# State space layer: skew of 16 steps, and copies and low parts moved between ScalarE, VectorE and GpSimd

## What was changed

- The second half runs 16 steps behind the first instead of 20.
- Input copies 6 and 7 of 32 are made by VectorE; ScalarE's count `bu_cp` skips them (`on_act` maps a copy's number to the count to wait for).
- Turned copies 8 to 14 of the second half of the steps are on VectorE and copy 15 on ScalarE; before, 8 to 11 were on ScalarE and 12 to 15 on VectorE.
- ScalarE rounds all four quarters of the GLU's first weights ahead of the second gelu; before, three ahead and one behind.
- GpSimd's low parts of activation tiles 0 to 6 wait for VectorE's turned copies; tiles 7 to 15 are made by VectorE instead of GpSimd.
- In `bands` (small preparations inside the earlier feed-forward) two semaphores are replaced by VectorE waiting for each own instruction.

```diff
--- before.py
+++ after.py
@@ -205,7 +205,15 @@
     m = [ctx.enter_context(nc.psum_tensor(f"m{n}", [P, 512], F32)) for n in range(6)]
     five_a, five_b = m[0:4], [bank[0], bank[1], m[4], m[5]]
     five_c = [bank[0], bank[1], m[4], m[5], bank[0], bank[1]]
-    SKEW = 20
+    SKEW = 16
+
+    def on_act(n):
+        return n + 1 if n < 6 else 6 if n < 8 else n - 1
+
+    def bu_parts(n):
+        rnd, i = n // 4 % 4, n % 4
+        to = (st0, st1)[n // 16][:, 1:65, :, 16 * rnd + i:16 * rnd + 16:4]
+        return to, (five_a, five_b)[rnd % 2][i][:, :].rearrange("p (k r t) -> p t r k", k=4, r=2)
 
     def spread_to(t, hh):
         return m[2 + hh][:, 0:T] if t == 3 else bank[1][:, T * hh:T * hh + T]
@@ -875,15 +883,11 @@
                         pr = slice(64 * h_, 64 * h_ + 64)
                         c0 = 32 * j + 16 * h_
                         a(c_lhs[r][pr, :, c0:c0 + 16], src[pr, r, :, :], ACT.Copy, scale=(1.0, -1.0)[r]).then_inc(sem("c_done"), 1)
-            for b in range(2):
-                st = (st0, st1)[b]
-                for rnd in range(4):
-                    for i in range(4):
-                        n = 16 * b + 4 * rnd + i
-                        s.wait_ge(sem("bu_mm"), n + 1)
-                        a(st[:, 1:65, :, 16 * rnd + i:16 * rnd + 16:4],
-                          (five_a, five_b)[rnd % 2][i][:, :].rearrange("p (k r t) -> p t r k", k=4, r=2),
-                          ACT.Copy).then_inc(sem("bu_cp"), 1)
+            for n in range(32):
+                if n not in (6, 7):
+                    s.wait_ge(sem("bu_mm"), n + 1)
+                    to, values = bu_parts(n)
+                    a(to, values, ACT.Copy).then_inc(sem("bu_cp"), 1)
             s.wait_ge(sem("c_loaded"), 16)
             s.wait_ge(sem("cl_ready"), 2)
             for r in range(2):
@@ -914,7 +918,7 @@
                 s.wait_ge(scan_step[n // 8], 3 * (127 if b else 62))
                 if b:
                     s.wait_ge(sem("st_carry"), n // 8 + 1)
-                a(turned[b][:, 4 * n:4 * n + 4, :, :],
+                a(turned[b][:, 4 * n:4 * n + 4, :, :] if b == 0 or n < 15 else turned_end[:, :, :, :],
                   (st0, st1)[b][:, 0:64 + b, :, 4 * n:4 * n + 4].rearrange("p t r k -> p k r t"), ACT.Copy).then_inc(sem("st_turned"), 1)
             for n in range(16):
                 turn(0, n)
@@ -924,14 +928,12 @@
                 turn(1, n)
             gelu(1, 0)
             glu_high(0)
-            for n in range(8, 12):
-                turn(1, n)
-            s.wait_ge(sem("st_turned"), 28)
-            s.wait_ge(sem("st_dve"), 4)
-            for q in range(3):
+            turn(1, 15)
+            s.wait_ge(sem("st_turned"), 25)
+            s.wait_ge(sem("st_dve"), 7)
+            for q in range(4):
                 hi(g0, q)
             gelu(1, 1)
-            hi(g0, 3)
             glu_high(1)
             gelu(1, 2)
             glu_high(2)
@@ -1399,12 +1401,10 @@
             wide = lambda n: s5t[:, n, :].unsqueeze(2).to_broadcast([P, 64, 16])
             if stage == 0:
                 v.wait_ge(sem("s5_loaded"), 16)
-                e.tensor_tensor(b_tmp[:, :, :], b_raw[:, r, :, :], wide(c_re), ALU.mult).then_inc(sem("b_first"), 1)
+                chain(e.tensor_tensor(b_tmp[:, :, :], b_raw[:, r, :, :], wide(c_re), ALU.mult))
             elif stage == 1:
-                e.tensor_tensor(b_tmp2[:, :, :], b_raw[:, 1 - r, :, :], wide(c_im), ALU.mult).then_inc(sem("b_second"), 1)
+                chain(e.tensor_tensor(b_tmp2[:, :, :], b_raw[:, 1 - r, :, :], wide(c_im), ALU.mult))
             else:
-                v.wait_ge(sem("b_first"), q + 1)
-                v.wait_ge(sem("b_second"), q + 1)
                 v.wait_ge(sem("b_zero"), q // 2 + 1)
                 for h_ in range(2):
                     pr = slice(64 * h_, 64 * h_ + 64)
@@ -1640,14 +1640,19 @@
             def carry(h):
                 g = slice(32 * h, 32 * h + 32)
                 e.tensor_copy(st1[:, 0, :, g], st0[:, 64, :, g]).then_inc(sem("st_carry"), 1)
-            v.wait_ge(sem("bu_cp"), 8)
+            for n in (6, 7):
+                v.wait_ge(sem("bu_mm"), n + 1)
+                to, values = bu_parts(n)
+                e.tensor_copy(to, values).then_inc(sem("bu_dve"), 1)
+            v.wait_ge(sem("bu_cp"), on_act(5))
+            v.wait_ge(sem("bu_dve"), 2)
             for c in range(1, 128 + SKEW):
                 if c == SKEW + 1:
-                    v.wait_ge(sem("bu_cp"), 16)
+                    v.wait_ge(sem("bu_cp"), on_act(15))
                 if c == 64:
-                    v.wait_ge(sem("bu_cp"), 24)
+                    v.wait_ge(sem("bu_cp"), on_act(23))
                 if c == 64 + SKEW:
-                    v.wait_ge(sem("bu_cp"), 32)
+                    v.wait_ge(sem("bu_cp"), on_act(31))
                 for step in range(3):
                     if c < 128:
                         scan(0, c, step)
@@ -1660,12 +1665,16 @@
             v.wait_ge(scan_step[1], 3 * 127)
             v.wait_ge(sem("st_carry"), 2)
             v.wait_ge(sem("y5_mm"), 2)
-            for n in range(12, 16):
-                to = turned[1][:, 4 * n:4 * n + 4, :, :] if n < 15 else turned_end[:, :, :, :]
-                e.tensor_copy(to, st1[:, 0:65, :, 4 * n:4 * n + 4].rearrange("p t r k -> p k r t")).then_inc(sem("st_dve"), 1)
+            for n in range(8, 15):
+                e.tensor_copy(turned[1][:, 4 * n:4 * n + 4, :, :],
+                              st1[:, 0:65, :, 4 * n:4 * n + 4].rearrange("p t r k -> p k r t")).then_inc(sem("st_dve"), 1)
             g0 = PH["glu"][0]
             for q in range(4):
                 lo(g0, q)
+            v.wait_ge(act_ready, DT * ACTS["glu"] + 7)
+            for k in range(7, DT):
+                v.wait_ge(act_hi, DT * ACTS["glu"] + k + 1)
+                e.tensor_tensor(act[:, k, T:2 * T], y5[:, k, :], act[:, k, 0:T].bitcast(F32), ALU.subtract).then_inc(act_ready, 1)
 
             def glu(i, w, src=bank):
                 drain(i, w, ev[:, w, :], src=src)
@@ -1811,7 +1820,8 @@
             e.memset(c_lhs[0][:, :, :], 0.0).then_inc(sem("s5_zero"), 1)
             g.wait_ge(sem("bu_mm"), 32)
             e.memset(c_lhs[1][:, :, :], 0.0).then_inc(sem("s5_zero"), 1)
-            act_low("glu", lambda k: y5[:, k, :])
+            g.wait_ge(sem("st_dve"), 7)
+            act_low("glu", lambda k: y5[:, k, :], range(7))
             square_sum("post_s5", lambda i, w: None, lambda i, w: (sem("glu_y"), 2 * i + (w + 1)))
         if "ffn1" in plan:
             feed_forward("ffn1", "ffn1", True)
@@ -2318,8 +2328,10 @@
                             for j, lhs in ((0, bl_lhs), (1, b_lhs)):
                                 for i in range(4):
                                     if k == 0 and r == 0 and j == 0:
-                                        if n >= 8:
-                                            pe.wait_ge(sem("bu_cp"), n - 8 + i + 1)
+                                        if n == 12 and i >= 2:
+                                            pe.wait_ge(sem("bu_dve"), i - 1)
+                                        elif n >= 8:
+                                            pe.wait_ge(sem("bu_cp"), on_act(n - 8 + i))
                                         elif n == 4 and i == 2:
                                             pe.wait_ge(sem("k_done"), 2)
                                     pr = slice(32 * i, 32 * i + 32)
@@ -2330,17 +2342,19 @@
 
             def outputs(b):
                 width = (64, 65)[b]
-                pe.wait_ge(sem("bu_cp"), 32)
+                pe.wait_ge(sem("bu_cp"), on_act(31))
                 pe.wait_ge(sem("k_done"), 2)
                 pe.wait_ge(sem("s5_zero"), 1)
                 pe.wait_ge(sem("c_done"), 8)
                 if b:
                     pe.wait_ge(sem("y5_gelu"), 1)
                 for kt in range(DT):
-                    if b == 0 or kt < 12:
+                    if b == 0 or kt < 8:
                         pe.wait_ge(sem("st_turned"), 16 * b + kt + 1)
+                    elif kt < 15:
+                        pe.wait_ge(sem("st_dve"), kt - 7)
                     else:
-                        pe.wait_ge(sem("st_dve"), kt - 11)
+                        pe.wait_ge(sem("st_turned"), 25)
                     if b and kt == 14:
                         pe.wait_ge(sem("y5_gelu"), 3)
                     dst, per = (five_c, 7) if b else (five_a, 8)
```

## The program it belongs to

```python
bu_re = jnp.einsum('blgh,gph->blgp', u, bb_re)
bu_im = jnp.einsum('blgh,gph->blgp', u, bb_im)
...
# x_t = a * x_(t-1) + bu_t, complex
_, _, s_re, s_im = lax.associative_scan(combine, (a_re, a_im, bu_re, bu_im), axis=1)
y = (jnp.einsum('ghp,blgp->blgh', c_re.astype(jnp.float32), s_re)
     - jnp.einsum('ghp,blgp->blgh', c_im.astype(jnp.float32), s_im)
     + d_skip.astype(jnp.float32).reshape(S5_GROUPS, S5_GROUP) * u)
y = jax.nn.gelu(y.reshape(b_, L, D_MODEL), approximate=False)
val, gate = jnp.split(y @ w_glu, 2, axis=-1)
return val * jax.nn.sigmoid(gate)
```

## Baseline

| what | value |
|---|---|
| median of 3 runs | 3665.36 us (3663.19 to 3666.58) |
| profiled execution: time / span | 3666.71 us / 3664.9 us |
| PE / DVE / ACT / POOL busy | 95% / 64% / 50% / 14% |
| mean granted TensorE clock | 0.966 of full speed |
| scan, first to last instruction | 2554.77 to 2693.51 us |
| last output matmul before the GLU's first pair | ends about 2703.99 us |
| GLU's first pair of units | 2703.99 to 2717.31 us |
| one tile of it where nothing is waited for | 0.70 us (2704.79 to 2705.48) |

### Profiler output for the unedited kernel

How to read it: one execution, slowest core, us unless ns; L and a number is a source line. 1 busy time by engine, 2 the same in 40 slices (tenths; PEclk the granted TensorE clock), 3 DMA queues, 4 the chain that set the end, 5 groups by cost and what they waited for, 6 DMA issues and landing times.

```text
span 3664.9 us, 63244 instructions
## 1 busy us (share of the span) xinstructions
PE 3494.7 (95%) x21734; PEld 3044.6 (83%) x21734; DVE 2328.7 (64%) x3735; ACT 1850.0 (50%) x2789; POOL 511.6 (14%) x555
## 2 busy tenths in 40 slices
PE   9999999999999999999999999999469999999997
PEld 8886878888888888878788888887458788888886
DVE  5676565555555766775765565777965665565566
ACT  4466454545454654544554454554554554444443
POOL 0000410011114100214000001133022100000105
PEclk9998999999999999999999999998589999999999
DMA  6560445555555555534455555652025465555555
GB/s 211 172 190 30 161 144 192 184 194 183 191 185 191 167 191 168 164 134 150 144 189 192 186 188 189 198 190 96 25 94 187 138 195 190 185 187 193 184 185 187
DMA packets 176004, 615.99 MB, mean 168 GB/s; under 512 B 18998, under 2 KB 28280, under 8 KB 175624
## 3 DMA queue, kind: packets, MB, share of 16 engines
q1 hardware_dynamic: 173180, 609.35, 51.2%
q10 hardware_dynamic: 2700, 4.96, 0.5%
HBM read 611.35 MB, written 2.88 MB: 168 GB/s over the span
## 4 chain that ended last, share of the span: by engine, by line
PE 89%; DVE 8%; ACT 1%; issue 1%; POOL 0%; DMA 0%; ACTq 0%; DVEq 0%; POOLq 0%; SPq 0%
PE bank L1839 53%; PE bank L1842 27%; DVE prod L1632 2%; PE m L1862 2%; DVE st L1635 1%; DVE st L1637 1%; DVE w_lo L982 1%; PE m L1852 1%; PE m L1864 1%; PE m L2045 0%; DVE y L1007 0%; PE m L2066 0%; PE m L2230 0%; ACT w_hi L418 0%; POOL act L1713 0%
## 5 line engine op out<-in xcount | busy, mean ns | idle before, releaser
L982 DVE TENSOR_TENSOR w_lo<-w_raw,w_hi 128x1024 fp32r<-128x1024 f32 x1086 | 1333.7, 1249 | 840.7 <-ACT w_hi L418 835.3
L1839 PE MATMUL bank<-act,w_hi 128*128 128x512 f32 x6016 | 1513.8, 393 | 8.6 <-DVE w_lo L982 7.8
L418 ACT ACTIVATE w_hi<-w_raw 128x1024 fp32r<-128x1024 f32 x1090 | 1130.3, 1055 | 397.3 <-PE bank L1842 350.7
L1839 PEld LDWEIGHTS bank<-act,w_hi 128*128 128x128 f32 x6016 | 1082.9, 189 | 209.2 <-DVE w_lo L982 9.0
L1842 PEld LDWEIGHTS bank<-act,w_lo 128*128 128x128 f32 x6016 | 822.0, 191 | 59.0
L1842 PE MATMUL bank<-act,w_lo 128*128 128x256 f32 x6016 | 839.8, 282 | 0.0
L1839 PE MATMUL bank<-ffn,w_hi 128*128 128x512 f32 x2432 | 613.2, 393 | 1.2 <-DVE w_lo L986 1.0
L427 ACT ACTIVATE low<-bank 128x256 f32<-128x256 f32 x542 | 207.9, 384 | 778.1 <-PE bank L1842 777.3
L1839 PEld LDWEIGHTS bank<-ffn,w_hi 128*128 128x128 f32 x2432 | 436.3, 189 | 79.2 <-DVE w_lo L986 1.2
L990 DVE TENSOR_TENSOR ev<-bank,low 128x256 f32<-128x256 f32 x468 | 198.3, 424 | 248.3 <-ACT low L427 244.0
L1842 PEld LDWEIGHTS bank<-ffn,w_lo 128*128 128x128 f32 x2432 | 333.8, 190 | 25.1
(11 more groups left out here) (401 smaller groups left out, 2526.9 us busy)
## 6 DMA issues: line engine op xcount, KB each, us to landing
w_raw<-stream SPq DMA_DIRECT2D x1148, 512.0 KB, 3.3
bias<-toeplitz SPq DMA_DIRECT2D x4, 512.0 KB, 9.1
out<-res SPq DMA_DIRECT2D x4, 512.0 KB, 2.9
res<-x_t SPq DMA_DIRECT2D x2, 512.0 KB, 8.7
res<-x_t ACTq DMA_DIRECT2D x2, 512.0 KB, 10.9
bias<-toeplitz SPq DMA_DIRECT2D x4, 256.0 KB, 11.4
b_raw<-s_b ACTq DMA_DIRECT2D x1, 1024.0 KB, 5.1
c_raw<-s_c ACTq DMA_DIRECT2D x1, 1024.0 KB, 5.9
```

Source lines behind the costliest of these rows:

```text
L418: a(w_hi[:, q, :], w_raw[:, q, :], ACT.Copy).then_inc(hi_ready, 1)
L982: e.tensor_tensor(w_lo[:, q, :], w_raw[:, q, :], w_hi[:, q, :].bitcast(F32), ALU.subtract).then_inc(lo_ready, 1)
L1839: mm(bank[w][:, 0:2 * n], w_hi[:, q, wt], x(h * hk + k, 0, 2 * n), start=(h == 0 and k == 0), stop=False)
```

## Measured

Run time stayed within half a per cent, down by 0.28%.

| | before | after |
|---|---|---|
| median of 10 runs (lowest to highest) | 3663.64 us (3660.92 to 3666.58) | 3653.03 us (3651.73 to 3654.82) |
| ratio, with 95% interval | | 0.9972 (0.9964 to 0.9979) |
| profiled execution: time / span | 3666.71 / 3664.9 us | 3653.85 / 3652.0 us |
| mean granted TensorE clock | 0.966 | 0.968 |

The gain is 10.6 us; the interval allows 7.7 to 13.2.

What follows compares the result with a forecast made beforehand. VectorE's scan was taken to bound this part, with the output matmuls and the GLU waiting for its end. The gains 6.1 + 0.4 + 2.2 = 8.7 us gave 3656.7 us, range 3653.0 to 3661.0.

Steps and rivals of the forecast that it cites:

- Front of the scan: Scan's start: VectorE's two input copies start it about 1.8 us earlier; 111 paired steps instead of 107 spend the earlier start.
- Back of the scan: Lone steps at the scan's end: sixteen without GpSimd's stretch take 13.6 us, not 19.9; scan ends 6.1 us earlier.
- Turned copies: Between scan and output matmuls: VectorE's copy takes 0.7 us, ScalarE's 1.1, so outputs start 0.4 us earlier still.
- Weight roundings: Ahead of the GLU: ScalarE's four end about when output tile 13 does, so they cost little.
- its way to end slower: GpSimd's held-back low parts collide with VectorE's weight low parts, TensorE stands before first pair; about 3668 us, chance slower 0.03.
- Entry of the GLU: GLU's first pair: with low parts on VectorE, TensorE runs nearly through, 2.2 us less than 13.3 us.
- Chained waits: In the feed-forward: VectorE waiting for its own instructions should cost under 0.5 us.

## Afterwards

### Why the prediction held for the time, and which of its reasons failed

The forecast was 8.7 us less than 3665.36 us, 3656.7 us, in a range from 3653.0 to 3661.0. The kernel took 3653.03 us against 3663.64, 10.6 us less with an interval of 7.7 to 13.2. It lies 3.7 us under the forecast, at the edge of the range; 1.7 us of that is a lower time of the kernel before. Between the layer's norm and the end of the GLU's first pair the trace shows 8.70 us. That this is the forecast to the digit is luck: two misses cancel. The scan ended 6.92 us sooner behind the norm, not 6.1, of which about 0.65 us is TensorE's clock and not the change (an estimate, worked out under "Front of the scan"), and behind the scan 1.78 us were gained, not 2.6. The 1.9 us beyond 8.70 lie inside the interval, and the same upstream stages began this layer anywhere within 5.3 us from trace to trace; where these 1.9 us come from was not shown.

**The main cause** is that the scan's second half ends 6.9 us earlier, counted from the norm (151.99 us after it, not 158.91), and that something is ready to use it. Changing the skew alone, in the kernel before, brought the scan's end forward by 6.33 us, but the whole stretch by only 3.10: ScalarE was still at its gelu and high parts and came to its four turned copies 2.97 us after the scan had ended. Putting just those turned copies back in the changed kernel cost 2.41 us from the scan's end on. So the skew and the turned copies belong together, though the two were not run as a pair without the rest. The parts don't add up: the skew alone brought 3.10 of the 8.70 us, and everything but the skew 6.55.

**Front of the scan**, predicted: VectorE's two input copies start the scan earlier, but it then waits for later copies, and the early start is spent on four more paired steps (steps that scan both halves of the channels); net 0.3 us lost at the end of the first half. Right in mechanism: the scan waited 1.47 us for ScalarE, and 111 paired steps took 105.31 us, where 107 had taken 101.52. Net it gained 0.61 us. TensorE's inputs came sooner: the first eight input matmuls took 0.45 us against 0.70 before, as the clock still stood at 2.4 GHz for a part of the inputs. The windows view, 6 us from the first input matmul on, shows it in the column PEclk (0.50 is 1.2 GHz all through). Its columns are the stretch, its length, each engine's busy time, PEclk, DMA share and GB/s. The kernel before:

```profile
2537.06:2543.06 6.00, 6.00 (x112) 6.00 (x116) 6.00 (x16) 0.00 (x0) 0.00 (x0) 0.50 0.01 3
```

The kernel after:

```profile
2532.90:2538.90 6.00, 6.00 (x124) 6.00 (x126) 6.00 (x16) 0.00 (x0) 0.00 (x0) 0.56 0.01 3
```

The share is the clock's and differs from run to run: with the same front it was 0.54 to 0.67 in the kernels with a skew of 16 and 0.50 in the one with a skew of 20. The time from the norm to the first paired step follows it. With a skew of 16 and the two copies on VectorE it was 33.36 us at 0.54, 33.03 at 0.56 (the changed kernel), 32.78 at 0.58, 32.63 at 0.61 and 31.97 at 0.67. The kernel before with only its skew at 16, so without the moved copies, took 33.68 us at 0.50, in line with these. So at a skew of 16 nothing is left to see of the moved input copies, and about 33.68 - 33.03 = 0.65 us of the measured gain is the clock (an estimate, since no trace has the changed front of a skew of 16 at 0.50). At a skew of 20, where the later copies are not waited for, the moved copies brought 1.8 us (35.63 against 37.43, both at 0.50).

**Back of the scan**, predicted: sixteen lone steps (only the second half is left) without GpSimd's collision take 13.6 us, not 19.9. The size was right (13.65 against 19.96). The prediction did not say what keeps GpSimd away; the part of the change made for it, the wait that holds GpSimd's first low parts until VectorE's turned copies are done, is not what does it. Without that hold the lone steps still took 13.65 us and the stretch 174.12 against 173.97 us. At a skew of 16 the scan is over (2682.47 us) when ScalarE makes the first high part (from 2682.56 us), which GpSimd needs to start. At a skew of 20 the hold is worth something: twenty lone steps took 17.03 us with it and 19.96 in the kernel before. Of the 6.31 us at the back, 3.38 are four lone steps and 2.93 the collision outrun. The Trainium skill, page "SBUF — State Buffer", section "Who interferes with whom", says that a VectorE instruction with two SBUF inputs contends with a GpSimd instruction that reads SBUF. The traces agree: the adds took 0.65 us beside GpSimd's subtractions and 0.23 without.

**Turned copies**, predicted: worth 0.4 us, the difference of one copy (0.7 against 1.1 us). As a difference to the kernel before this came out: TensorE's first matmul on them started 0.80 us behind the scan's end, not 1.14. In the kernel before TensorE had stood 10.73 us for them:

```profile
2694.69 0.70 PE L2354 MATMUL m<-turned,c_lhs 128*64 128x65 f32 x8 [10.73 <-ACT turned L917]
```

But as a reason for moving the copies it was the wrong one. The prediction compared lengths of copies and left out where ScalarE would be once the scan ended 6 us earlier: with the last eight turned copies back on their old engines, and the hold on GpSimd cut to the four copies that VectorE then made, that first matmul started 3.79 us behind the scan's end, 2.99 later than in the changed kernel. From there to the end of the first pair, 0.58 us came back: TensorE then did not wait 1.09 us for a weight low part, but the output matmuls took 9.35 us in place of 8.84 (granted clock 0.71 in place of 0.78, so more of them at 1.2 GHz). That leaves 2.41 us.

**Weight roundings** (all four ahead of the gelu), predicted to cost little. ScalarE's four ended at 2691.2 us, 0.9 after output tile 13, so they cost about that, and nothing at the end, since the low parts of the later tiles came in time. What the prediction missed is on the weight side: GpSimd's held low parts now meet VectorE's weight low parts, which take 1.6 us each in place of 1.17, and TensorE waits 1.09 us for the third. The prediction had this collision only as its way to end slower, and put it at nothing in the sum. Taking the hold away did not cure it, since GpSimd's seven then took 11.69 us and ended at the same time.

**Entry of the GLU**, predicted: 2.2 us, because VectorE makes the low parts faster than GpSimd. The first pair did shrink, from 13.32 to 11.25 us, but this step failed in its cause. With all low parts on GpSimd the entry took 22.03 us from the scan's end, against 21.98. What had slowed GpSimd before (8.00 us for nine) was its neighbour: two of the nine took 1.47 and 1.71 us where 0.72 is the shortest. The first ran beside VectorE's low part of the fourth weight quarter, which came late because its rounding stood behind the gelu; the eighth, late by then, ran beside the next weight low part. In the kernel before:

```profile
2708.09 1.23 DVE L982 TENSOR_TENSOR w_lo<-w_raw,w_hi 128x1024 fp32r<-128x1024 f32 x1 [5.84 <-ACT w_hi L418]
...
2714.29 1.57 DVE L982 TENSOR_TENSOR w_lo<-w_raw,w_hi 128x1024 fp32r<-128x1024 f32 x1 [4.97 <-ACT w_hi L418]
```

With the fourth rounding moved ahead of the gelu, GpSimd's nine took 6.32 us. Moving it back, with the low parts on GpSimd, cost 1.16 us and brought back 8.02 us and TensorE's wait at the last tile. Whether VectorE's low parts would have cured it with the rounding left behind the gelu was not run.

After the change 1.78 us were gained from the scan's end to the end of the first pair, where 2.6 was forecast: 2.07 in the pair and 0.34 in the start of the outputs, and 0.46 because the output matmuls took 8.84 us, not 9.30 (granted clock 0.78, not 0.72), less the 1.09 us that TensorE waits for the weight low part. This wait is the term that the sum lacked.

**Chained waits**, predicted to cost under 0.5 us. No cost was seen; the kernels with the chained waits started this layer at 2530.3 to 2535.6 us, the two with the old semaphores at 2532.13 and 2534.64. They were not tried alone.

### What to carry to other kernels

When a change makes a serial stage end earlier, list what each consumer engine is doing at the new end, in its program order: the gain is limited by the one that still has other work in front, and a copy may have to change engines for its place in the order rather than for its speed. When an engine looks slow in a stretch, check what ran beside it before giving its work away; moving the neighbour may do the same. And a wait that protects one schedule can be idle, or move the collision elsewhere, in the next: here it is idle at one skew and worth 2.9 us at another. Last, a sum that comes out to the digit proves none of its terms: here the clock and a wait that was left out made up the difference.

### What the runs showed of the hardware

- The collision between VectorE and GpSimd hits either side. A GpSimd subtraction of 128x256 took 0.72 us alone (its shortest), and 1.70 us (median) beside VectorE's 128x1024 subtractions.
- Beside a row of VectorE's fp32 copies it waited for the whole row, not for one copy. In the kernel without the hold, GpSimd's first subtraction started at 2684.41 us and took 3.57 us, ending 0.6 us behind the last of seven copies of 0.68 us each; in the kernel before with a skew of 16 it took 2.00 us and again ended 0.6 us behind the last copy. The copies were not slowed (4.79 us for seven against 4.76). The Trainium skill, page "SBUF — State Buffer", section "Who interferes with whom", says that a copy can enter a mode that takes the shared port pair, and that whoever issues first blocks the other for the whole instruction. The traces agree that a copy blocks GpSimd; that GpSimd did not get its turn after one copy, though it was waiting, is what they show beyond that.
- Of VectorE's instructions the 128x64 adds fared worst in proportion: 0.65 us against 0.23.
